# Delta heads and linear recurrence as small steps between the large matmuls of layer 0; x loaded first and in parts

**Profile.** One profiled execution on the slowest core, in us unless ns is written; L12 is line 12 of the kernel. 1 busy time (PEld: TensorE's weight loads), 2 busy tenths in 40 slices (PEclk: granted clock), 3 DMA queues, 4 the chain that ended last, 5 costly groups with the idle time before them and its releaser, 6 DMA issues.

```text
span 3373.6 us, 53539 instructions
## 1 busy us (share of the span) xinstructions
PE 3098.2 (92%) x21986; PEld 2921.2 (87%) x21986; DVE 1634.0 (48%) x1797; ACT 1108.3 (33%) x1082; POOL 129.7 (4%) x139
## 2 busy tenths in 40 slices
PE   4999748998999999999988789999999999999987
PEld 3999726767999999999988788549999999999987
DVE  4664436654544444444456555335544444444454
ACT  2333332012332333324334223323333433334333
POOL 2000000001100000000002000001100000000012
PEclk9999866778999999999999889999999999999998
DMA  4545301023455555555545333345455555555542
GB/s 123 162 150 151 116 11 40 26 61 99 153 167 162 163 167 167 163 162 165 169 129 159 95 114 98 86 123 185 150 166 168 164 162 164 168 165 162 163 136 78
DMA packets 454687, 456.33 MB, mean 135 GB/s; under 512 B 22217, under 2 KB 440074, under 8 KB 453981
## 3 DMA queue, kind: packets, MB, share of 16 engines
q1 hardware_dynamic: 454608, 455.23, 43.6%
HBM read 446.97 MB, written 8.22 MB: 135 GB/s over the span
## 4 chain that ended last, share of the span: by engine, by line
PE 84%; DVE 7%; ACT 4%; issue 2%; DMA 1%; SPq 0%; POOL 0%; ACTq 0%; DVEq 0%; POOLq 0%
PE ps L1210 83%; ACT Wh L1240 2%; PE ps L1217 2%; DVE Wl L1598 1%; DVE acc L1694 1%; DVE Al L1621 0%; DMA W<-in_w_in_a 0%; DVE TT L1870 0%; SPq L464 0%; ACT ckT L1508 0%; DMA W<-in_w_o_c 0%; DMA gw<-in_lru_wi 0%; DVE S L1893 0%; DVE hT L1625 0%; POOL ssacc L2215 0%
## 5 line engine op out<-in xcount | busy, mean ns | idle before, releaser
L1598 DVE TENSOR_TENSOR Wl<-W,Wh 128x2048 fp32r<-128x2048 f32 (+2 forms) x408 | 910.3, 2233 | 1121.5 <-ACT Wh L1240 1121.5
L1240 ACT ACTIVATE Wh<-W 128x2048 fp32r<-128x2048 f32 (+2 forms) x408 | 757.7, 1860 | 1197.1 <-PE ps L1210 1167.2
L1210 PE MATMUL ps<-Ah,Wh 128*128 128x288 f32 x3344 | 991.1, 296 | 34.1 <-DVE Wl L1598 27.8
L1210 PE MATMUL ps<-Ah,Wl 128*128 128x288 f32 x3344 | 990.3, 296 | 0.0
L1210 PE MATMUL ps<-Al,Wh 128*128 128x288 f32 x3344 | 990.2, 296 | 0.0
L1210 PE MATMUL ps<-Bh,Wh 128*128 128x288 f32 x2704 | 799.2, 296 | 11.5 <-DVE Bl L1911 10.3
L1210 PE MATMUL ps<-Bl,Wh 128*128 128x288 f32 x2704 | 800.8, 296 | 0.0
L1210 PE MATMUL ps<-Bh,Wl 128*128 128x288 f32 x2704 | 800.5, 296 | 0.0
L1210 PEld LDWEIGHTS ps<-Ah,Wh 128*128 128x128 f32 x3344 | 630.1, 188 | 39.3 <-DVE Wl L1598 29.0
L1210 PEld LDWEIGHTS ps<-Al,Wh 128*128 128x128 f32 x3344 | 630.5, 189 | 0.5
L1210 PEld LDWEIGHTS ps<-Ah,Wl 128*128 128x128 f32 x3344 | 629.9, 188 | 0.3
(11 more groups left out here) (398 smaller groups left out, 2430.1 us busy)
## 6 DMA issues: line engine op xcount, KB each, us to landing
W<-in_w_up SPq DMA_DIRECT2D x128, 1024.0 KB, 5.4
W<-in_w_down SPq DMA_DIRECT2D x128, 1024.0 KB, 5.2
W<-in_w_in_a SPq DMA_DIRECT2D x48, 1024.0 KB, 5.4
W<-in_w_ple_gate SPq DMA_DIRECT2D x32, 1024.0 KB, 5.2
W<-in_w_out_a SPq DMA_DIRECT2D x16, 1024.0 KB, 5.2
CK<-in_cache_ckv SPq DMA_DIRECT2D x64, 256.0 KB, 2.5
W<-in_w_o_c SPq DMA_DIRECT2D x16, 1024.0 KB, 5.3
W<-in_w_ukv SPq DMA_DIRECT2D x12, 1024.0 KB, 5.7
```

The lines of the kernel that those rows point to most:

```text
L1210: return m.nc.tensor.matmul(out, w, x, start=start, stop=stop)
L1240: last = A(x, w, ACT.Copy)
L1598: last = TT(low, w, f(high), SUB)
```

**Starting point.**

| | us |
|---|---|
| median of 3 runs | 3389.01 (3373.65, 3389.01, 3390.18) |
| the profiled execution | 3375.43, span 3373.6 |
| PE busy | 3098.2 (92%) |
| PE weight loads (PEld) | 2921.2 (87%) |
| DVE busy | 1634.0 (48%) |
| ACT busy | 1108.3 (33%) |
| POOL busy | 129.7 (4%) |
| mean granted clock of TensorE | 0.946 |

**Reference program.**

```python
hn = rmsnorm(h)
qkv, z, b, a, lx, ly = split(hn @ w_in)          # 3072, 1024, 8, 8, 1024, 1024 columns
qkv = silu(causal_conv(qkv))                     # 4 taps
q = l2norm(q) * DK ** -0.5;  k = l2norm(k)       # 8 heads of 128
beta = sigmoid(b);  g = -exp(a_log) * softplus(a + dt_bias)
o, s_new = gated_delta(q, k, v, beta, g, s0)     # per head: (I + A)^-1, then o and the state
o = rmsnorm(o) * silu(z)
xb = causal_conv(lx) + bias                      # RG-LRU, 8 blocks of 128
a = exp(-8 * sigmoid(xb @ wa + ba) * softplus(-lambda))
hs = scan(h = a * h + sqrt(1 - a * a) * sigmoid(xb @ wi + bi) * xb)
mix = concat(o, hs * gelu(ly)) @ w_out;  h = h + mix
```

**Change tried.**

`first` holds the least place of each step. TensorE's list (the first eight output slots are the rows of `w_out` for the recurrence, with steps between; the last eight those for the heads, without), and the order on VectorE (ScalarE's is alike, with `high(4 * u + q + 3)`; `piece` is an evacuation, one of three taps or a product of the recurrence):

```diff
-    k16(S_QKV, 0, *A, m.fl_done, 0, norm=0)
-    with pe.Fori(1, 6) as t:
-        k16(S_QKV, t, *A, None, 0)
...
-    with pe.Fori(0, HG // 2) as t:
-        heads(t)
...
+    for u, (kind, i) in enumerate(UNITS):
...
+            for part in range(2):
+                pe.wait_ge(m.split_done if part else m.half_split, s + 1)
+                if u >= 2 and half == part == 0:
+                    pe.wait_ge(m.unit_ev, u - 1)
+                for k in range(4 * part, 4 * part + 4):
...
+                    if u == 0 and kt in (1, 3, 5, 7):
+                        x_turned(4 + kt // 2)
+                    if k % 2 == 1:
+                        side(8 * u + kt // 2)
+        if u == 0:
...
+            norm_sum(0)
...
+    for s in range(S_OUT, S_OUT + 8):
+        out_slot(s)
+    for _ in steps:
+        pass
+    for s in range(S_OUT + 8, S_OUT + 16):
+        out_slot(s)
```

```diff
+    for u in range(NU):
+        for q in range(4):
+            low(4 * u + q + 2)
+            side(8 * u + 2 * q)
+            piece(u, q)
+            side(8 * u + 2 * q + 1)
```

A step of pair `p` on the three engines, here the first half of a level of the inverse on TensorE and on VectorE, both heads of the pair in one step, and the norm of q and k on VectorE:

```diff
+            pe.wait_ge(m.g_lt, 6 * p + n)
+            for x in range(2):
+                for c in range(2):
+                    last = mm(ps[:, P + x, 128 * c:128 * c + 128], m.A0[:, x, 128 * c:128 * c + 128],
+                              m.TT[:, x, 0, c, :], True, True)
...
+            last.then_inc(m.g_q, 1)
+            yield
...
+            dve.wait_ge(m.g_q, 6 * p + n)
...
+            TT(m.Qs[:], chunks(ps[:, P:P + 2, 0:SEQ]), four(lev[:, n]), MUL).then_inc(m.g_qc, 1)
+            yield
...
+        dve.wait_ge(m.l2_sum, pair_step("l2_sum", p))
+        own.after(TS2(m.ms16[0:16, :], ps[0:16, P, 0:NT], EPS, None, ADD))
+        V.reciprocal(m.rs16[0:16, :], m.ms16[0:16, :]).then_inc(m.l2_inv, 1)
+        dve.wait_ge(m.l2_rt, pair_step("l2_rt", p))
+        newton(m.rs16[0:16, :], m.ms16[0:16, :], m.nf16[0:16, :])
```

The banks: large products use 0 to 3, the steps 4 to 7 (`P`, `Q` = 4, 6). The low parts of the weights now lie in the ring itself, over the weights (`Wi`), and the old `Wl` holds the states and small tiles. So a load waits for TensorE. Slots are split by halves:

```diff
+    m.Wi = at("Wi", o, [4, 2048], F32R)
+    def load_a(s):
+        if s >= 4:
+            sp.wait_ge(m.slot_used, s - 3)
...
+    def low(h):
+        s, part = h // 2, h % 2
+        dve.wait_ge(m.wh_done if part else m.half_wh, s + 1)
...
+        TT(x, w, f(y), SUB).then_inc(m.split_done if part else m.half_split, 1)
```

SP's order, with states, gates and row outputs among the slots:

```diff
+    small(m.prow[0:32, 0, :], a["norm_mix_g"].rearrange("l (k p) -> (l k) p", p=128), m.l_gain)
+    load_x(0)
+    small(m.xstok[0:NS, :], a["x_sample"].rearrange("b t n -> (b t) n"), m.l_xs)
+    load_x(1)
+    load_a(0)
+    load_x(2)
+    load_x(3)
+    load_a(1)
...
+    gate_at, out_at, in_at = {6: 0, 18: 1, 24: 2, 32: 3}, {26: 0, 38: 1, 50: 2, 63: 3}, {28: 1, 40: 2, 52: 3}
+    for s in range(4, S_OUT + 16):
+        load_a(s)
...
+        if s in gate_at:
+            gate_weights(gate_at[s])
+        if s in out_at:
+            state_out(out_at[s])
+        if s in in_at:
+            state_in(in_at[s])
```

The first tap of a convolution and the copy of beta go from VectorE to ScalarE. The norm of q and k and that of the output are made per pair, four times each. The scan of a part runs over its 576 columns in one instruction, with the first decay of each sequence set to 0 and the old state added in. The start takes the copy of tile n+1 ahead of the low part of tile n:

```diff
+    for n in range(9):
+        if n < 8:
+            dve.wait_ge(m.x_tr, n + 1)
+            b = 2 + 2 * (n % 3)
+            V.tensor_copy(m.hT[:, 2 * n:2 * n + 2, :], ps[:, b:b + 2, 0:NT]).then_inc(m.h_ready, 1)
+        if n:
+            dve.wait_ge(m.h_ready, n)
+            f_low(n - 1, 0, C_MIX, m.Ah, m.Al)
+        if n == 3:
+            low(0)
+            low(1)
```

More of the change, by code:

```diff
@@ L330, in memory @@
[L330 to L351, removed]
@@ new lines, in pair, with side_steps, side @@
+        last.then_inc(m.g_ds, 1)
+        yield
+        pe.wait_ge(m.s8_done, p + 1)
+        for x in range(2):
+            last = to_all(ps[:, P + x, 0:NT], m.rs16[0:8, :], x)
+        last.then_inc(m.on_mm, 1)
+        yield
+    def side_steps():
+        for p in range(PAIRS):
+            yield from pair(p)
+    steps = side_steps()
+    def side(e):
+        if e in SIDE:
+            next(steps)
+    pe.wait_ge(m.l_id, 16)
+    pe.wait_ge(m.l_gain, 16)
+    tr(ps[:, 0, 0:32], m.prow[0:32, 0, :], 32).then_inc(m.gain_tr, 1)
@@ L1264, in scalar_program, with side_steps, side @@
+    BA_U = unit_of("ba", 0)
+    def side_steps():
+        for p in range(PAIRS):
+            yield from pair(p)
+    steps = side_steps()
+    def side(e):
+        if e in SIDE:
+            next(steps)
     act.wait_ge(m.l_id, 16)
     A(m.identr[:], m.ident[:], ACT.Copy).then_inc(m.identr_set, 1)
-    split(0, 0, 0)
-    split(0, 1, 0)
-    act.wait_ge(m.lam_abs, BASE["lam_abs"] + 1)
-    own.after(A(m.lsp[:, 1, 0:8], m.lsp[:, 0, 8:16], ACT.Exp, scale=-1.0))
-    A(m.lsp[:, 1, 8:16], m.lsp[:, 1, 0:8], ACT.Ln, bias=1.0).then_inc(m.lam_ln, 1)
@@ L1410, in scalar_program @@
-    with act.Fori(0, 4) as t:
-        k16(S_OUT, t, lambda u: f_round(t * 2 + u, 1, C_FFN, m.Ah))
+    act.wait_ge(m.gain_done, BASE["gain_done"] + 1)
+    for n in range(8):
+        if n == 4:
+            high(0)
+            high(1)
+        f_round(n, 0, C_MIX, m.Ah)
+    high(2)
+    root_at = (1, 0)
+    for u in range(NU):
+        for q in range(4):
+            high(4 * u + q + 3)
+            side(8 * u + 2 * q)
+            if (u, q) == root_at:
+                root(0)
+            piece(u, q)
+            side(8 * u + 2 * q + 1)
@@ new lines, in scalar_program @@
+    for s in range(S_OUT, S_OUT + 8):
+        for q in range(2):
+            e = 8 * NU + 4 * (s - S_OUT) + 2 * q
+            high(2 * s + q + 3)
+            side(e)
+            if s == S_OUT and q == 1:
+                act.wait_ge(m.unit_ev, NU)
+                A(m.z[:, 6:8, :], m.z[:, 6:8, :], ACT.Silu).then_inc(m.z_act, 1)
+            if s == S_OUT + 1 and q == 0:
+                mixed(2)
+            side(e + 1)
+    for _ in steps:
+        pass
+    mixed(3)
+    for s in range(S_OUT + 8, S_OUT + 16):
+        for q in range(2):
+            if 2 * s + q + 3 < 2 * S_FFN0:
+                high(2 * s + q + 3)
+            elif s == S_OUT + 15 and q == 0:
+                split(S_FFN0, 0, 0)
+            if q == 1 and s > S_OUT + 8:
+                f_round(s - S_OUT - 9, 1, C_FFN, m.Ah)
@@ new lines, in conv_tap @@
+    def conv_tap(n, w):
+        kind, i = UNITS[CONVS[n]]
+        tile, u = FIRST[kind] + 2 * i, n % 2
+        col = C_LCONV + 2 * i + 8 * w if kind == "x" else C_CONV + tile + 24 * w
+        if w == 1:
+            dve.wait_ge(m.tap0, n + 1)
+        for d in range(2):
+            x_w, o = m.pre[:, u, d, w:w + PRE - 3], m.acc[:, u, d, 0:PRE - 3]
+            last = STT(o, x_w, m.par[:, col + d:col + d + 1], o, MUL, ADD)
+        if w < 3:
+            own.after(last)
+        else:
+            last.then_inc(m.conv_done, 1)
@@ new lines, in side_steps, with side @@
+    def side_steps():
+        for p in range(PAIRS):
+            yield from pair(p)
+    steps = side_steps()
+    def side(e):
+        if e in SIDE:
+            next(steps)
+    dve.wait_ge(m.gain_tr, BASE["gain_tr"] + 1)
+    V.tensor_copy(m.par[:, 0:32], ps[:, 0, 0:32]).then_inc(m.gain_done, 1)
+    dve.wait_ge(m.gain_done, BASE["gain_done"] + 1)
+    for n in range(9):
+        if n < 8:
+            dve.wait_ge(m.x_tr, n + 1)
+            b = 2 + 2 * (n % 3)
+            V.tensor_copy(m.hT[:, 2 * n:2 * n + 2, :], ps[:, b:b + 2, 0:NT]).then_inc(m.h_ready, 1)
[5 more added lines that the diff above has]
+            low(1)
```

1575 lines of the change are left out of this document (902 added, 673 removed).

**After the run.** Run time went down by 5.3%.

The changed kernel takes 3204.56 us (median of 4 runs, 3201.52 to 3210.52), the kernel before 3389.07 (4 runs on the same chip, 3373.65 to 3390.18): ratio 0.9474, 95% interval 0.9456 to 0.9493, 184.5 us less. Predicted were 3192, in a range of 3125 to 3285. The profiled execution of the changed kernel took 3210.52 (span 3208.7) against 3375.4 (3373.6): 164.9 us less in spans, where the sum of the prediction said 182.

What follows compares the result with a forecast made beforehand. TensorE bounds the projections and feed-forward; between projections, an engine-to-engine chain does. Terms -381.4 + 180 - 16 (projections' own waits) - 25 + 45 + 15 = -182 from 3375.4 gave 3193, stated as 3192, range 3125 to 3285.

Steps and rivals of the forecast that it cites:

- Middle stretch, -381.4: Between input and output projection: 381.4 us without large matmuls vanish, their work moved to 112 steps between groups of 12.
- Small matmuls, +180: The moved steps' small fp32 matmuls stay on TensorE, the bound there: 180 us more, ends 165 and 205.
- Start, -25: Kernel start: x in parts ahead of weights, copies ahead of low parts; 25 us less, ends 15 and 35.
- Waits on the steps, +45: At the steps, TensorE waits for late VectorE or ScalarE answers: 45 us more, ends 15 and 120.
- 14 us for low parts and taps ahead of the levels: At the inverse's levels: a weight low part or two convolution taps can stand ahead on VectorE, 14 us.
- Clock, +15: Among the steps: clock returns under 12 large matmuls, about eight long waits may cost 2 each; +15, ends 0 and 60.
- At no cost: Slot transfers, SP's queue order and ScalarE's table loads add nothing; VectorE's wait for six row outputs 0 to 4 us.
- 1 (late answers): At the steps: VectorE and ScalarE answer late nearly everywhere, waits 130 instead of 45, 3278 us; chance 0.14.
- 2 (cleaner): Whole change cleaner: waits 15, small matmuls 170, clock 5, start gain 30, 3138 us; chance 0.13.
- 3 and 4 (the clock swings, or stays down): Interleaved stretch at 1.2 GHz: a third of 492 us, 3342 us, chance 0.05; or throughout, 3670 us, chance 0.02.
- 5: Interleaved in name only: one queue holds a step and large matmuls behind it, some 100 us more, 3293; chance 0.04.

Runs made afterwards that it cites:

- e7_two: Changed kernel with the steps, from the fourth on, run two by two, back to back, at the place of the second: 3293.17 us, ratio 0.9744 to before.
- e1_gaps: Changed kernel with the next step 3.24 instead of 1.62 places behind each of eight sums of squares ending in a VectorE reciprocal: 3165.02 us.
- e3_both: Changed kernel with wider gaps behind the eight reciprocal sums and the row-output stores issued four loads earlier: 3159.28 us.
- e5_own: Changed kernel plus 80 fp32 matmuls of 288 columns, each alone at a place between groups of 12 large matmuls without a step: 3244.86 us.
- e6_at: Changed kernel plus 80 fp32 matmuls of 288 columns, each right behind a step, so no interruption is added: 3231.01 us.

**Why the prediction was right, step by step.**

**Middle stretch, -381.4.** Right. Between 53 us and the end of the output projection one stretch without large matmuls is over 10 us, by little (10.5 us from start to start, at 221 us: a wait of 3.07 and 512-column products at half clock); everywhere else the steps run in between. e7_two shows the condition: it is worth its sum only while each answer fits in a place.

**Small matmuls, +180.** 196 at full clock (work 599.8 less 403.5 for the large ones), 16 over, inside the ends 165 to 205. But the prediction gave half clock as the reason for the upper end, and that is not in this number. It isn't the number of interruptions either (e7_two); which of its priced items was too low was not traced.

**Start, -25.** Right: forecast large matmuls from 20, second slot 41 to 48, second unit at 54.5; measured 21.9, 41.2 to 49.6, 53.3.

**Waits on the steps, +45.** Over-sized: the steps' waits and those that the projections kept are 28.8 us together. Norm of q and k 10.6 (forecast 11.7), output norm 7.6 (8), decay 1.6 (3.6). The 14 us for low parts and taps ahead of the levels did not come: 1.3. VectorE was busy 65% (367.1 of the 563.4 us from 80.6 to 644), not 79%: the same kind of work spread over 71 us more than I gave it, and my sum priced its instructions too high.

**Clock, +15.** This is the most mis-sized term: 93.0 us at 1.2 GHz cost 46.5, inside the ends 0 to 60. What a wait's cold stretch costs was right: I had priced it at 2 us, and e1_gaps measured 2.2, 17 in all. What failed is "it should come back each time": some steps bring the clock down by themselves. In the changed kernel six stretches, 20 us together, begin with no wait over 0.25 us just before them (at 199, 339 and 479 us behind the 8-column products, at 121, 267 and 407 at transposes and decays), and the last three output norms had theirs in e1_gaps without a wait.

**No term for interruptions.** The prediction took the large matmuls at the clean 0.1325 us whatever stood between them. That holds: the work of 113, 59 and 113 groups (changed kernel, e7_two, e3_both) is 599.8, 601.3 and 601.3 us.

**At no cost.** Right for the slot transfers and for SP's queue (no load was late: no wait of TensorE there goes to a transfer of weights). For ScalarE's tables it is nearly right: of 45 loads of 1.28 us in the stretch one reached TensorE, at 539.5 us ahead of the last pair's decay, in a wait of 1.56 us. The row outputs were put at 0 to 4 us: 3.46 of waiting, 6 with the clock.

Put together, from the second unit to the end of the output projection the forecast had 650 us (54.5 to 705), and it was 672: 26 less for waits (28.8, where 45 were forecast for the steps and some 10 left to the projections), 16 more for small matmuls, 31 more for the clock. That three misses of this size leave only 22 is partly luck: the forecast was too high in one and too low in two. The start gave 1 more, and the way to the feed-forward behind it 4 less than before. That is the 17 us between 182 and 164.9 in spans. In medians the gain was 184.5, since the profiled execution lay high among its runs (3210.52 of 3201.52 to 3210.52), and low among those before; the forecast of 3192 missed by 12.6.

**The rivals.** 1 (late answers) is out: level waits 1.3 us. 2 (cleaner) is what e3_both turns the kernel into (waits 4.2, forecast for it 15): 3159 measured, 3138 priced; its small matmuls took 198, 28 more than priced, its clock 12, 7 more, and its waits 11 less. 3 and 4 (the clock swings, or stays down) are out in their size: the clock cost 47 us in the changed kernel and 12 in e3_both, not 149 more than forecast. The Trainium skill's rule behind rival 3 ("TensorE: Matmul & The Clock Gate", "A second HAM failure mode: psum-queue depth-cycling") is half borne out: the clock did go down and up many times, but in e3_both, with 4.2 us of idle time in all, it did so seven times at steps where TensorE was busy, and for 24 us only. 5 was there in small, one store in one queue.

Of the things named to look for, five failed, most by little: one wait at a level was 1.1 us long (0.5 was the bound), and the stretches 200 to 300 and 500 to 600 us had clocks of 0.89 and 0.88 (0.9 was); one stretch without large matmuls was 10.5 us (10 was); the output projection ended at 725.7 us, not near 705; and of the eight waits behind reciprocals four were near 3 us and four near 1.5, as the prediction's own sum had it.

**What to carry to other kernels.**

A chain of small dependent steps is best spread between large matmuls, each answer given one gap of large matmuls; then it costs little but its own TensorE time, here 196 us at full clock of a stretch of 381, and the interruptions as such cost nothing that shows. Give the few steps with a long answer (a reciprocal, a root and a Newton step: 4.8 to 4.9 us) two or three gaps: a wait of 3 us costs over 5, since the clock is cold behind it. When two placements differ in time, take the clock out first, from the granted clock of each, before the difference is called the price of an instruction: here 12 of 13.9 us between two runs were clock. And a store that must land before an engine's next write belongs as early in its queue as its data allow, even where that queue has time.

**What the runs showed of the hardware.**

- A matmul of fp32 and 288 columns among fp32r ones costs 0.50 us at full clock at a place of its own (e5_own) and 0.49 behind other small ones (e6_at). Its last pass runs under the next large matmul, which makes that one look slower (0.35 us from start to start).
- TensorE's clock was 0.97 to 1.00 in 50 us windows with steps of 8-column products, transposes and 128-column fp32 matmuls between groups of 12 large ones (e3_both). It fell to half for a few us behind idle stretches of 3.0 us (86 us) and 3.46 us (678 us) of the changed kernel, and also, with TensorE busy all the while, behind 16 products of 8 columns (194 us of e3_both, one of ten such places in the traces of after, e1_gaps and e3_both). In the earlier trace rows transposes and 8-column products by themselves ran at half clock though TensorE was busy.
- A load of ScalarE's tables took 1.28 us; behind VectorE's reciprocal it cost nothing (the root starts at 522.67 us, as the reciprocal of 520.70 ends), and right ahead of an Exp that TensorE waited for (539.5 us) it was in the way.
